# Carrying the last wait on the operation in every compute engine's program of a two-layer encoder

### What does this kernel compute?

```python
def swiglu(h, w_gate, w_up, w_down):
    return (jax.nn.silu(h @ w_gate) * (h @ w_up)) @ w_down
...
    for l in range(DEPTH):
        h = rmsnorm(x, mix_norm_g[l])
        if l % 2 == 0:
            i = l // 2
            x = x + even_mixer(h, ev_w_in[i], ev_conv_w[i], ev_conv_b[i], ev_ln_g[i],
                               ev_ln_b[i], ev_pool_w[i], ev_pool_scale[i], ev_w_out[i])
        else:
            i = l // 2
            x = x + odd_mixer(h, od_w_in[i], od_fourier_w[i], od_v_ln_g[i], od_v_ln_b[i],
                              od_spatial_w[i], od_spatial_b[i], od_w_out[i])
        h = rmsnorm(x, ffn_norm_g[l])
        x = x + swiglu(h, ffn_w_gate[l], ffn_w_up[l], ffn_w_down[l])
    return rmsnorm(x, final_norm_g)
```

### What was edited?

The wait is no longer put into the queue at once. `Line` holds the last one back and writes the held one out when another comes. Compute operations of TensorE, ScalarE, VectorE and GpSimd are called through `carrying`, which hangs the held wait on the operation itself; GpSimd's memsets and all DMA starts are called through `behind`, which writes it out ahead, as before. `Line.on` is gone. The feed-forward, whose operations each carried one chosen wait, now names its waits in the order in which the last is that one for evictions; in `gu` and `dn` the bank's wait comes first, and is written out apart where a wait for weights or other inputs comes behind it.

```diff
     def __init__(self, eng, counted):
-        self.eng, self.counted, self.seen = eng, counted, {}
+        self.eng, self.counted, self.seen, self.held = eng, counted, {}, None
 
     def wait_ge(self, event, key):
         v = event.value[key] if self.counted else event.value.get(key, 0)
         if v > self.seen.get(id(event), 0):
             self.seen[id(event)] = v
-            self.eng.wait_ge(event.sem, v)
-
-    def on(self, op, event, key):
-
-        v = event.value[key] if self.counted else event.value.get(key, 0)
-        if v > self.seen.get(id(event), 0):
-            self.seen[id(event)] = v
-            op._wait_ge(event.sem, v)
-        return op
+            self.apart()
+            self.held = event.sem, v
+
+    def apart(self):
+
+        if self.held is not None:
+            self.eng.wait_ge(*self.held)
+            self.held = None
+
+    def carrying(self, operation):
+
+        def issue(*args, **kw):
+            held, self.held = self.held, None
+            op = operation(*args, **kw)
+            if held is not None:
+                op._wait_ge(*held)
+            return op
+        return issue
+
+    def behind(self, operation):
+
+        def issue(*args, **kw):
+            self.apart()
+            return operation(*args, **kw)
+        return issue
...
-    memset, dma = nc.gpsimd.memset, nc.gpsimd.dma_start
-    tensor_tensor, tensor_scalar = nc.gpsimd.tensor_tensor, nc.gpsimd.tensor_scalar
+    memset, dma = pool.behind(nc.gpsimd.memset), pool.behind(nc.gpsimd.dma_start)
+    tensor_tensor, tensor_scalar = pool.carrying(nc.gpsimd.tensor_tensor), pool.carrying(nc.gpsimd.tensor_scalar)
...
-    ps, mm = B.ps, nc.tensor.matmul
+    ps, mm = B.ps, pe.carrying(nc.tensor.matmul)
...
                 op = mm(ps[:, b, :], lhsT=w[kk], rhs=B.hTs[:, hp, kk, :], start=first and kk == 0, stop=kk == 3,
                         skip_group_check=not first)
-                if kk == 0 and free is not None:
-                    pe.on(op, *free)
...
-                    gu(st, m, "P7", Am, False, (E.snap, (l, st, m, "x2")))
+                    pe.wait_ge(E.snap, (l, st, m, "x2"))
+                    gu(st, m, "P7", Am, False)
...
-    ps, activation = B.ps, nc.scalar.activation
+    ps, activation = B.ps, act.carrying(nc.scalar.activation)
...
-    tensor_tensor, tensor_scalar = nc.vector.tensor_tensor, nc.vector.tensor_scalar
-    scalar_tensor_tensor, tensor_copy = nc.vector.scalar_tensor_tensor, nc.vector.tensor_copy
+    tensor_tensor, tensor_scalar = dve.carrying(nc.vector.tensor_tensor), dve.carrying(nc.vector.tensor_scalar)
+    scalar_tensor_tensor = dve.carrying(nc.vector.scalar_tensor_tensor)
+    tensor_copy, reciprocal = dve.carrying(nc.vector.tensor_copy), dve.carrying(nc.vector.reciprocal)
+    bn_stats, bn_aggr = dve.carrying(nc.vector.bn_stats), dve.carrying(nc.vector.bn_aggr)
...
             dve.wait_ge(E.snap, (l, st, g, what))
-            op = tensor_tensor(out=x, in0=x, in1=ps[:, b, :], op=ALU.add).then_inc(*E.addb.up((l, st, g, what)))
-            dve.on(op, E.gu, (l, st, after, g))
+            dve.wait_ge(E.gu, (l, st, after, g))
+            tensor_tensor(out=x, in0=x, in1=ps[:, b, :], op=ALU.add).then_inc(*E.addb.up((l, st, g, what)))
```

More of the change, by code:

```diff
@@ L479, in sp_program @@
     sp = Line(nc.sync, counted)
-    dma = nc.sync.dma_start
+    dma = sp.behind(nc.sync.dma_start)
     x, xres, out = T["x"], T["xres"], T["out"]
@@ L840, in sp_program @@
         sp.wait_ge(E.x_out[i], (1, NST - 1, i))
+    sp.apart()
 def pool_program(nc, counted, T, B, E):
     pool = Line(nc.gpsimd, counted)
-    memset, dma = nc.gpsimd.memset, nc.gpsimd.dma_start
-    tensor_tensor, tensor_scalar = nc.gpsimd.tensor_tensor, nc.gpsimd.tensor_scalar
+    memset, dma = pool.behind(nc.gpsimd.memset), pool.behind(nc.gpsimd.dma_start)
+    tensor_tensor, tensor_scalar = pool.carrying(nc.gpsimd.tensor_tensor), pool.carrying(nc.gpsimd.tensor_scalar)
     def root(n, pos):
@@ L1283, in ffn, with gu @@
         nn = 2 * l + 1
-        def gu(st, g, p, b, first, free=None):
+        def gu(st, g, p, b, first):
             n = item_of(st, g)
@@ L1309, in gu, with dn @@
                         skip_group_check=not first)
-                if kk == 0 and free is not None:
-                    pe.on(op, *free)
             op.then_inc(*E.gu.up((l, st, p, g)))
-        def dn(st, p, i, b, first, free):
+        def dn(st, p, i, b, first):
             n = 19 * st + 12 + DOWN.index(p)
@@ L1326, in dn @@
                         skip_group_check=not first)
-                if j == 0:
-                    pe.on(op, *free)
             op.then_inc(*E.dn.up((l, st, p, i)))
@@ L1337, in ffn @@
                     if g >= 2:
-                        free = (E.silu if GL[g - 2][0] == 0 else E.mul), (l, st, g - 2, "x4")
+                        if GL[g - 2][0] == 0:
+                            pe.wait_ge(E.silu, (l, st, g - 2, "x4"))
+                        else:
+                            pe.wait_ge(E.mul, (l, st, g - 2, "x4"))
                     elif st == 0:
-                        free = E.opj, (l, 31)
+                        pe.wait_ge(E.opj, (l, 31))
                     else:
-                        free = E.acc, (l, st - 1, "P4", g)
@@ L1343, in ffn @@
-                    gu(st, g, "P1", A, True, free)
+                        pe.wait_ge(E.acc, (l, st - 1, "P4", g))
+                    gu(st, g, "P1", A, True)
                 if m >= 0:
                     Am, Cm = m % 2, 4 + m % 2
-                    gu(st, m, "P7", Am, False, (E.snap, (l, st, m, "x2")))
+                    pe.wait_ge(E.snap, (l, st, m, "x2"))
+                    gu(st, m, "P7", Am, False)
                 if g < NJ:
                     if g >= 2:
-                        free = E.addb, (l, st, g - 2, "x1")
-                    else:
-                        free = (E.acc, (l, st - 1, "P4", 2 + g)) if st > 0 else None
@@ L1352, in ffn @@
-                    gu(st, g, "P2", Bb, True, free)
-                    gu(st, g, "P6", A, False, (E.snap, (l, st, g, "x1")))
+                        pe.wait_ge(E.addb, (l, st, g - 2, "x1"))
+                    elif st > 0:
+                        pe.wait_ge(E.acc, (l, st - 1, "P4", 2 + g))
+                    gu(st, g, "P2", Bb, True)
+                    pe.wait_ge(E.snap, (l, st, g, "x1"))
+                    gu(st, g, "P6", A, False)
                 if m >= 0:
-                    gu(st, m, "P4", Am, False, (E.snap, (l, st, m, "x3")))
+                    pe.wait_ge(E.snap, (l, st, m, "x3"))
@@ L1356, in ffn @@
+                    gu(st, m, "P4", Am, False)
                 if g < NJ:
                     if g >= 2:
[L1358 to L1361, removed]
+                        pe.wait_ge(E.addb, (l, st, g - 2, "x2"))
+                    elif st > 0:
+                        pe.wait_ge(E.acc, (l, st - 1, "P3", 2 + g))
@@ L1362, in ffn @@
+                    gu(st, g, "P5", C, True)
                 if m >= 0:
-                    gu(st, m, "P3", Cm, False, (E.addb, (l, st, m, "x3")))
+                    pe.wait_ge(E.addb, (l, st, m, "x3"))
+                    gu(st, m, "P3", Cm, False)
             n = 0
@@ L1376, in ffn @@
             for i in range(4):
-                free = ((E.silu, (l, st, 20, "x4")), (E.mul, (l, st, 21, "x4")), (E.addb, (l, st, 20, "x1")),
-                        (E.addb, (l, st, 21, "x1")))[i]
-                dn(st, "P1", i, i, True, free)
+                if i == 0:
+                    pe.wait_ge(E.silu, (l, st, 20, "x4"))
+                elif i == 1:
+                    pe.wait_ge(E.mul, (l, st, 21, "x4"))
+                else:
+                    pe.wait_ge(E.addb, (l, st, 18 + i, "x1"))
+                dn(st, "P1", i, i, True)
                 between()
             for i in range(4):
-                dn(st, "P2", i, 4 + i % 2, True,
-                   (E.addb, (l, st, 20 + i, "x2")) if i < 2 else (E.acc, (l, st, "P2", i - 2)))
+                if i < 2:
+                    pe.wait_ge(E.addb, (l, st, 20 + i, "x2"))
+                else:
+                    pe.wait_ge(E.acc, (l, st, "P2", i - 2))
+                dn(st, "P2", i, 4 + i % 2, True)
                 between()
             for i in range(4):
-                dn(st, "P6", i, i, False, (E.acc, (l, st, "P1", i)))
+                pe.wait_ge(E.acc, (l, st, "P1", i))
+                dn(st, "P6", i, i, False)
                 between()
             for i in range(4):
-                dn(st, "P7", i, i, False, (E.acc, (l, st, "P6", i)))
+                pe.wait_ge(E.acc, (l, st, "P6", i))
+                dn(st, "P7", i, i, False)
                 between()
@@ L1392, in ffn @@
                 for i in (i0, i0 + 1):
-                    dn(st, "P5", i, 4 + i % 2, True,
-                       (E.acc, (l, st, "P2", i + 2)) if i < 2 else (E.acc, (l, st, "P3", i - 2)))
+                    if i < 2:
+                        pe.wait_ge(E.acc, (l, st, "P2", i + 2))
+                    else:
```

(40 more changed lines are left out.)

### Where does the old version spend its time?

One profiled execution on the slowest core, in us unless ns is written; L12 is line 12 of the kernel. 1 busy time (PEld: TensorE's weight loads), 2 busy tenths in 40 slices (PEclk: granted clock), 3 DMA queues, 4 the chain that ended last, 5 costly groups with the idle time before them and its releaser, 6 DMA issues.

```text
span 2685.6 us, 36780 instructions; the slowest of 8 cores (2646.2 to 2685.6 us)
## 1 busy us (share of the span) xinstructions
PE 2414.0 (90%) x12232; PEld 1132.7 (42%) x12232; DVE 1695.4 (63%) x2765; ACT 1001.8 (37%) x1836; POOL 581.5 (22%) x826
## 2 busy tenths in 40 slices
PE   4995768788999999999999998979899999999998
PEld 2442533333444444443444447434344444444443
DVE  2478764577557656656737887356766766666664
ACT  3551740334134224323416545024424433533441
POOL 3344000432022032013007981023201001001001
PEclk9998889899999999999999998989999999999999
DMA  8995389996777687576598653787775566466345
GB/s 179 204 186 97 68 250 313 242 221 147 265 208 253 221 226 241 201 250 208 192 264 211 182 138 99 259 302 141 172 265 200 177 213 223 161 219 223 148 168 190
DMA packets 236059, 545.58 MB, mean 203 GB/s; under 512 B 26464, under 2 KB 154720, under 8 KB 228320
## 3 DMA queue, kind: packets, MB, share of 16 engines
q1 hardware_dynamic: 164624, 495.46, 56.0%
q0 software_dynamic: 71248, 47.76, 13.4%
HBM read 450.65 MB, written 140.25 MB: 220 GB/s over the span
## 4 chain that ended last, share of the span: by engine, by line
PE 65%; DVE 12%; DMA 10%; issue 5%; POOL 4%; SPq 2%; ACT 1%; DVEq 0%; POOLq 0%; ACTq 0%
PE ps L1308 30%; PE ps L1324 18%; PE ps L1268 6%; PE ps L1143 3%; DVE sb_X L2160 3%; DMA xres<-sb_X 2%; DVE sb_G L2205 2%; PE ps L1163 2%; PE ps L1129 2%; DVE sb_G L2188 2%; DMA sb_w_in<-ev_w_in 1%; DVE sb_Wt L1971 1%; DMA sb_prep<-ffn_w_down 1%; POOL sb_vrs L1074 1%; PE ps L1195 1%
## 5 line engine op out<-in xcount | busy, mean ns | idle before, releaser
L1308 PE MATMUL ps<-sb_hTs,sb_slot 128*128 128x512 bf16 x4592 | 1036.1, 384 | 68.8 <-DVE sb_X L2160 33.7
L1308 PEld LDWEIGHTS ps<-sb_hTs,sb_slot 128*128 128x128 bf16 x4592 | 442.9, 99 | 656.2 <-DVE sb_X L2160 53.3
L2160 DVE TENSOR_TENSOR sb_X<-sb_X,ps 128x512 f32<-128x512 f32 x528 | 354.4, 683 | 333.2 <-PE ps L1308 313.7
L1324 PE MATMUL ps<-sb_slot,sb_G 128*128 128x512 bf16 x2464 | 547.9, 381 | 12.9 <-DVE sb_X L2212 7.7
L1736 ACT ACTIVATE sb_X<-ps 128x512 f32<-128x512 f32 x528 | 314.8, 597 | 575.3 <-PE ps L1308 568.8
L1324 PEld LDWEIGHTS ps<-sb_slot,sb_G 128*128 128x128 bf16 x2464 | 239.6, 98 | 296.9 <-issue 12.0
L2212 DVE TENSOR_TENSOR sb_X<-sb_X,ps 128x512 f32<-128x512 f32 x224 | 153.5, 686 | 247.8 <-PE ps L1324 247.8
L856 POOL TENSOR_SCALAR sb_rs<-sb_ss 128x1 f32<-128x1 f32 x128 | 43.3, 338 | 1166.0 <-ACT sb_hb L1574 984.5
L2188 DVE TENSOR_TENSOR sb_G<-sb_X 128x512 bf16<-128x512 f32 x264 | 189.3, 717 | 9.1
L2205 DVE TENSOR_TENSOR sb_G<-sb_G 128x512 bf16<-128x512 bf16 x352 | 161.4, 459 | 38.1 <-DVE sb_G L2205 1.4
L1913 DVE SCALAR_TENSOR_TENSOR sb_hb<-sb_xin,sb_rs,sb_gain 128x1024 bf16<-128x1024 f32 x112 | 149.3, 1333 | 46.2 <-POOL sb_rs L859 46.1
(11 more groups left out here) (144 smaller groups left out, 2684.7 us busy)
## 6 DMA issues: line engine op xcount, KB each, us to landing
sb_slot<-gud SPq DMA_DIRECT2D x130, 896.0 KB, 7.3
sb_slot<-wds SPq DMA_DIRECT2D x56, 1408.0 KB, 8.1
sb_xin<-xres SPq DMA_DIRECT2D x80, 512.0 KB, 5.5
xres<-sb_xo SPq DMA_DIRECT2D x64, 512.0 KB, 8.8
sb_X<-xres SPq DMA_DIRECT2D x64, 512.0 KB, 9.7
sb_xin<-x SPq DMA_DIRECT2D x32, 512.0 KB, 6.2
sb_xo<-x SPq DMA_DIRECT2D x32, 512.0 KB, 9.2
xres<-sb_X SPq DMA_DIRECT2D x32, 512.0 KB, 12.6
```

The lines of the kernel that those rows point to most:

```text
L1308: op = mm(ps[:, b, :], lhsT=w[kk], rhs=B.hTs[:, hp, kk, :], start=first and kk == 0, stop=kk == 3, skip_group_check=not first)
L1324: op = mm(ps[:, b, :], lhsT=B.G[:, GP[wp], j, i * 128:(i + 1) * 128], rhs=B.slot[AT[n]][:, j * 512:(j + 1) * 512], start=first and j == 0, ...
L2160: op = tensor_tensor(out=x, in0=x, in1=ps[:, b, :], op=ALU.add).then_inc(*E.addb.up((l, st, g, what)))
```

### What were the times without the change?

| | |
|---|---|
| time, median of 3 runs | 2692.28 us (2690.32 to 3021.63) |
| the profiled execution's own time | 2687.05 us |
| its span on the slowest core | 2685.6 us |
| spans of the 8 cores | 2646.2 to 2685.6 us |
| TensorE busy | 2414.0 us (90%) |
| VectorE busy | 1695.4 us (63%) |
| ScalarE busy | 1001.8 us (37%) |
| GpSimd busy | 581.5 us (22%) |
| HBM traffic | 220 GB/s over the span |

### Did it help?

The edit saved 1.2% of the run time.

The kernel after took 2658.98 and 2659.68 us, against 2690.32 to 2694.17 us before: a ratio of 0.9882, 95% interval [0.9836, 0.9929], so some 32 us less.

What follows compares the result with a forecast made beforehand. The path was taken as mostly TensorE (65% of the chain), with 137 us of issue about the most cheaper waiting could touch. Savings of 6 and 14 us, less a few given back, made about 17 from 2692: 2675 us, range 2648 to 2696.

Steps and rivals of the forecast that it cites:

- by an amount under 2%: Whole kernel: chance 0.89 of a time within 2%, 0.06 of faster by over 2%, 0.05 of slower by over 2%.
- The saving per hand-over: Mixer, between a projection's end and the sigmoid: folding saves about 0.05 us of 0.02 wait and 0.04 issue.
- that of the feed-forward: VectorE's dependent sums at line 2205: some 117 operations on the chain, each 0.05 us shorter, 6 us saved.
- The mixers, norms and projections: Outside the feed-forward: half of the chain's 137 us issue taken to lie there, a fifth of it removed, 14 us.
- For TensorE, where waits are met early, nothing comes: TensorE's matmuls: no gain, as separate waits gave 0.216 us each and the feed-forward's folded waits 0.218.
- The feared loss: Matmul groups outside the feed-forward: carried waits hold back weight loads, 0.16 us on some 600 groups, 97 us; given little chance.
- transfers and the next bound: Whole kernel: these give a few microseconds of the saving back.

### Why the prediction had the direction, and where its size fell short

The main cause: VectorE waits for its own last operation in its chains of dependent steps, and the wait as an instruction of its own made each step 0.07 us longer (0.53 us against 0.46 from one sum of blocks to the next). In the stretches where VectorE sets the pace, this stood on the path to the end. With VectorE's program alone changed the kernel took 2657.3 us, as little as with all engines changed (2659 us); with all but VectorE's changed it took 2682.1 us against 2690.2; with only VectorE's waits on itself folded, 2665.4 us; with everything changed but the waits between the feed-forward's sums put back, 2673.3 us.

- That the time falls, and by an amount under 2%, was right. The forecast was 17 us, the measured gain about 32 us: the mechanism was right and the size was half.
- The saving per hand-over, put at 0.05 us from the wait's 0.02 and the 0.04 us of issue behind it, was nearly right. On VectorE's dependent sums it measured 0.07, as the issue ahead of the operation shrank from 0.03 to 0.02 too. The Trainium skill's page "VectorE: DVE Perf Modes" (The DRAIN you can't avoid) reports that chained operations took as long with a semaphore after each as with one after the last, and concludes that the semaphore costs nothing extra. Here a wait between dependent operations does cost something when it stands apart: 0.03 + 0.02 + 0.04 = 0.09 us on the chain, against 0.02 us of issue when it is carried.
- The Trainium skill's page "Perfetto Trace Analysis" (Per-engine timelines) has a sequencer-only instruction hold its sequencer until its semaphore is there and only then fetch the next one, while a VectorE operation is pushed on into a queue and waits there. This would make a wait apart dear just when it is the last to be met; the shorter step agrees, but no run here shows the queue itself.
- The term that was mis-sized is that of the feed-forward, 6 us, worked out from the share that the sums of line 2205, VectorE's sums of gated products, have of the chain of the whole run. (Its 2% is rounded: the chain has 1.7%, some 100 sums, which would have made it 5 us.) Putting back the waits of these sums and of the sums of weight blocks lost 14 us, 6.9 and 5.8 of it in the first of the four gate/up stages of each layer. The forecast left out the weights' sums, which VectorE makes in those stages alone: 40 more operations there in layer 0, each group of four a chain. In that stage VectorE keeps TensorE waiting: before, TensorE's weight loads waited there 20.3 us for VectorE's additions, against 3.9 us in the second stage, as the waits of TensorE's weight loads for the stretches 517 to 678 us and 822 to 967 us of the kernel before say (us, times, longest):

```profile
PEld ps L1308 <- DVE sb_X L2160: 20.3, 11, 3.1
...
PEld ps L1308 <- DVE sb_X L2160: 3.9, 5, 1.5
```

- The forecast spread its 6 us over the sums wherever the chain met them. In the later three gate/up stages, where TensorE sets the pace, the kernel after is no shorter in layer 0 (435.0 us against 435.1) and 1.4 us shorter in layer 1, though each stage's sums became cheaper. An engine's presence on the chain does not say that a shorter step there shortens the stage: TensorE had the same work left.
- In the first gate/up stage of layer 0, 162.4 us before and 155.2 after, the idle time ahead of VectorE's sums fell. In the kernel before (stretch 520 to 690 us) and then in the kernel after (515 to 680 us; every operation called through the helper has its line, 173), by form, idle time last:

```profile
L2205 DVE TENSOR_TENSOR sb_G<-sb_G 128x512 bf16<-128x512 bf16 x44 | 18.7, 425 | 4.9 <-DVE sb_G L2188 0.5
L2154 DVE TENSOR_TENSOR sb_slot<-sb_slot 128x1024 bf16<-128x1024 bf16 x20 | 13.8, 690 | 1.6
L2154 DVE TENSOR_TENSOR sb_G<-sb_G 128x1024 bf16<-128x1024 bf16 x12 | 8.3, 690 | 0.9
```

```profile
L173 DVE TENSOR_TENSOR sb_G<-sb_G 128x512 bf16<-128x512 bf16 x44 | 18.7, 425 | 1.5
L173 DVE TENSOR_TENSOR sb_slot<-sb_slot 128x1024 bf16<-128x1024 bf16 x20 | 13.8, 690 | 0.5
L173 DVE TENSOR_TENSOR sb_G<-sb_G 128x1024 bf16<-128x1024 bf16 x12 | 8.3, 690 | 0.3
```

  That is 7.4 us of idle time before and 2.3 after, 5.1 us less. Not all of it is the stage's gain, and there is a second part that the forecast did not have: TensorE's clock. TensorE pauses while VectorE works through such a chain, and its pauses became shorter, the longest regular one by 0.49 us, seven steps of 0.07 (four sums of gated products and three of weight blocks stand ahead of it). On core 3 before and core 1 after (the bracket is the pause ahead of the matmuls):

```profile
556.27 1.83 PE L1308 MATMUL ps<-sb_hTs,sb_slot 128*128 128x512 bf16 x4 [2.63 <-DVE sb_X L2160]
```

```profile
550.08 1.04 PE L173 MATMUL ps<-sb_hTs,sb_slot 128*128 128x512 bf16 x4 [2.14 <-DVE sb_X L173]
```

  Right behind the first of these, from 556.4 to 559.8 us, the granted clock was 0.50 (1.2 of 2.4 GHz), and it fell so behind two more pauses of that stage; behind the second pause it did not fall, and core 1 has one such fall in the whole stage. Over the whole stage it was 0.95 and 0.98 on these cores, the third figure from the end:

```profile
516.90:677.00 160.10, 142.79 (x613) 60.46 (x614) 114.41 (x193) 65.25 (x114) 46.97 (x66) 0.95 0.82 179
```

```profile
512.30:667.30 155.00, 139.23 (x617) 59.63 (x618) 115.44 (x194) 65.15 (x114) 47.04 (x67) 0.98 0.88 189
```

  The medians over the cores are 0.945 before, 0.974 after, and 0.956 with the sums' waits put back, where the pauses of 2.63 us are back too. A straight line through all 48 cores of the six traces (an estimate; it misses a core by 0.7 us) gives this stage 1.6 us for each 0.01 of the clock, and 3.2 us between folded and unfolded sums at the same clock; in layer 1 it is 1.6 and 3.8 us. So of the 7.2 us the steps themselves gave some 3, and the higher clock most of the rest. That the clock fell less because the pauses were shorter is argued from this and not shown by a run of its own; in layer 1 the two go together only loosely.
- The mixers, norms and projections were put at 14 us. With the stages cut at their first matmuls, the medians over the cores on which VectorE stood still in the first projection (the only kind after) gave: first projection 1.8 us, convolution 0.2, output projections 2.1 and 1.9, the second layer's projections 3.4 and its Fourier transform 0.4, together some 10 us. That this is not far from 14 is luck in part, as half of the chain's issue was only assumed to lie there and a fifth of it to go.
- "For TensorE, where waits are met early, nothing comes" held for waits that are met early: from matmul to matmul the first projection took 0.216 us before and after. The forecast did not count those that are met late: there TensorE's start came 0.09 us sooner (0.05 us of issue instead of 0.14). With TensorE, ScalarE and GpSimd changed and VectorE not, all of this was worth 8 us.
- The feared loss, that a matmul which carries its wait holds back its weight load, is not there: sixteen matmuls behind a late release took 3.64 us after and 3.63 before. The forecast priced it from eight matmuls that took 1.89 us behind a late release instead of 1.73; but that row is of the kernel before, where the wait stood apart, and eight such matmuls took 1.90 us after. (0.16 us on 600 groups is 96 us, not 97.)
- That transfers and the next bound give a few microseconds back is hardly seen: on cores of the same kind no stage of the mixers became longer.

### What carries over to other kernels?

Look first for chains of dependent operations on one engine, where each step waits for the engine's own last one, and fold that wait into the operation; here it took 0.07 us off each step, and it was most of the gain. Before summing such steps up, cut the run into stages and ask of each which engine keeps the other waiting: waits between dependent sums were worth 13 us in two stages that VectorE paces, and under 2 us in six that TensorE paces. Where TensorE pauses for another engine, read its granted clock beside the pauses: here the clock went with some half of a stage's gain. And compare stage medians only over cores of the same kind. For an engine that finds its waits met early, folding them changed nothing here.

### What was not expected of the hardware?

On most cores a single stretch of VectorE stands still for some 24 us in the first projection, while GpSimd makes 19 products in a row. On core 1 of the kernel after, VectorE's and then GpSimd's timeline (start us, us, engine, line):

```profile
211.16 24.46 DVE L173 SCALAR_TENSOR_TENSOR sb_yTp<-sb_Wt,sb_Pq 128x1024 bf16<-128x1024 f32 x1
```

```profile
211.15 23.39 POOL L173 TENSOR_TENSOR sb_CW<-sb_convv,sb_mask 128x640 bf16<-128x640 f32 x19
```

The same operation takes 1.22 us a few microseconds earlier, and this one ends a microsecond after GpSimd's last product. On core 7 of the kernel before nothing stands still; there the two engines seem to take turns: three VectorE sums take 4.01 us, against 1.38 for three of the same form on core 3 once GpSimd is done, and 18 of GpSimd's products 27.55 us instead of 23.4 for 19. The Trainium skill's page "SBUF — State Buffer" (Who interferes with whom) says that a VectorE instruction with two inputs in SBUF contends with a GpSimd instruction that reads SBUF; of VectorE's 2-port modes it says that whoever issues first has the shared pair of ports for the whole instruction and the other fully blocks. The trace of core 1 agrees that VectorE blocks, but here for 19 instructions, not for one.

This happened on 5 of 8 cores in the profiled run before, on all 8 after, and on 6 to 7 of 8 in the experiments. The cores that escaped were the early ones: before, 2646.2, 2651.5 and 2658.5 us against 2665.9 to 2685.6 for the five others; with VectorE alone changed, 2613.0 and 2613.3 us against 2637.4 to 2655.9 for the six others. As each of the six profiled runs had cores on which VectorE stood still, and the metric is the slowest core, it did not change the comparison of times; it does change medians over all cores. Whether GpSimd's products could be spread out so that every core escapes was not tried.
